# Odd layer of a hybrid decoder step: who casts the high halves of the input weights

**Profiler page.** The page is one execution under the profiler, slowest core; times in us unless marked ns, Lnnn a source line. Parts: engine busy times, 40 slices in busy tenths (PEclk is TensorE's granted clock), DMA queues, the critical chain, the costliest instruction groups (busy, mean ns, idle before and its releaser), DMA issues. The chain is left out here.

```text
span 841.1 us, 11552 instructions; the slowest of 8 cores (31.8 to 841.1 us)
## 1 busy us (share of the span) xinstructions
PE 783.6 (93%) x4444; PEld 620.6 (74%) x4444; DVE 491.7 (58%) x768; ACT 411.9 (49%) x652; POOL 191.2 (23%) x195
## 2 busy tenths in 40 slices
PE   4999999998999868997999998879999899998996
PEld 3878899776777767985666766758888688887872
DVE  5441212266455546997666665763334588999882
ACT  4541124575111344666444553542323458898890
POOL 2510000000222111433113222512000345656000
PEclk9999999999999988999999999989999999999999
DMA  8942223113122371001600000055221751231140
GB/s 285 311 69 58 58 75 110 67 38 117 61 76 85 121 226 49 15 13 49 203 2 1 1 2 1 1 182 169 101 78 48 204 136 50 72 80 51 50 177 29
DMA packets 69009, 74.02 MB, mean 88 GB/s; under 512 B 5442, under 2 KB 53714, under 8 KB 68946
## 3 DMA queue, kind: packets, MB, share of 16 engines
q1 hardware_dynamic: 64050, 66.32, 26.6%
q10 hardware_dynamic: 4896, 6.89, 2.3%
HBM read 58.23 MB, written 14.96 MB: 87 GB/s over the span
## 5 line engine op out<-in xcount | busy, mean ns | idle before, releaser
L786 PE MATMUL l_pz<-l_w_even_high,l_x_even_high 128*128 128x512 f32 (+2 forms) x256 | 95.8, 374 | 13.7 <-DVE l_w_even_low L197 12.6
L2815 PE MATMUL l_rg_u<-l_x_odd_high,l_rg_w_parts 128*128 128x512 f32 x320 | 103.4, 395 | 3.1 <-DVE l_x_odd_low L197 3.1
L786 PE MATMUL l_pz<-l_w_even_low,l_x_even_high 128*128 128x512 f32 (+2 forms) x256 | 93.2, 364 | 0.0
L786 PE MATMUL l_pz<-l_w_even_high,l_x_even_low 128*128 128x512 f32 (+2 forms) x256 | 92.8, 363 | 0.0
L989 PE MATMUL l_scores<-l_KT,l_QT 96*128 96x512 f32 (+3 forms) x192 | 74.5, 515 | 1.8 <-ACT l_KT L1141 1.8
L2815 PEld LDWEIGHTS l_rg_u<-l_x_odd_high,l_rg_w_parts 128*128 128x128 f32 x320 | 61.0, 191 | 16.9 <-DVE l_x_odd_low L197 3.7
L786 PEld LDWEIGHTS l_pz<-l_w_even_high,l_x_even_high 128*128 128x128 f32 x256 | 48.9, 191 | 23.8 <-DVE l_x_even_low L197 10.6
L1344 POOL TENSOR_SCALAR l_att_diag<-l_ident,l_att_rden 128x128 f32<-128x128 f32 x64 | 37.8, 605 | 118.5 <-DVE l_att_rden L1402 114.0
L2815 PE MATMUL l_rg_u<-l_x_odd_low,l_rg_w_parts 128*128 128x512 f32 x160 | 63.3, 395 | 0.0
L1363 ACT ACTIVATE l_pr<-l_scores,l_score_maxima 128x896 f32<-128x896 f32 (+7 forms) x64 | 47.0, 739 | 20.8 <-DVE l_score_maxima L1000 20.0
L197 DVE TENSOR_TENSOR l_w_even_low<-l_w_even,l_w_even_high 128x512 fp32r<-128x512 f32 (+2 forms) x40 | 23.4, 618 | 55.5 <-ACT l_w_even_high L192 55.5
(11 more groups left out here) (288 smaller groups left out, 1772.6 us busy)
## 6 DMA issues: line engine op xcount, KB each, us to landing
l_w_even<-in_w_in_even SPq DMA_DIRECT2D x24, 256.0 KB, 3.2
l_out_w_raw<-in_w_out_even SPq DMA_DIRECT2D x8, 512.0 KB, 5.4
l_out_res<-in_x_p SPq DMA_DIRECT2D x8, 512.0 KB, 4.8
mid_l_x_mid<-l_out_y SPq DMA_DIRECT2D x8, 512.0 KB, 2.9
l_out_w_raw<-in_w_in_odd SPq DMA_DIRECT2D x7, 512.0 KB, 4.6
l_qm<-in_x_p SPq DMA_DIRECT2D x6, 512.0 KB, 9.5
l_out_w_late<-in_w_out_odd SPq DMA_DIRECT2D x3, 1024.0 KB, 7.2
l_x_even_low_space<-mid_l_cqk SPq DMA_DIRECT2D x8, 320.0 KB, 5.5
```

The lines of the kernel that those rows point to most:

```text
L786: mm = pe.matmul(z[:, 0, 0:n], x[:, k, i * P:(i + 1) * P], w[:, m % PARTS, 0:n], start=(k == 0 and part == 0), stop=(k == KC - 1 and part ...
L2815: mm = pe.matmul(out, w[:, k, :], x[:, k, ts], start=(k == 0 and part == 0), stop=(k == KC - 1 and part == 2))
```

**Starting point.**

- Median of 3 runs: 843.7 us (840.32 to 883.2)
- Profiled run: 842.93 us
- Span of core 0, the slowest: 841.1 us
- Busy PE, PEld: 783.6 us (93%), 620.6 us (74%)
- Busy DVE, ACT, POOL: 491.7 us (58%), 411.9 us (49%), 191.2 us (23%)
- The odd layer on core 0: from about 658.6 us to the end

**Task.**

```python
def odd_layer(x, h0, conv_buf, ln, w_in, conv_w, conv_b, w_a, b_a, w_x, b_x, lam, w_out):
    u, gate = jnp.split(rmsnorm(x, ln) @ w_in, 2, axis=-1)
    full = jnp.concatenate([conv_buf.astype(u.dtype), u], axis=1)
    xc = conv_b
    for tap in range(CONV_W):
        xc = xc + full[:, tap:tap + T] * conv_w[tap]
    xb = xc.reshape(B, T, RNN_BLOCKS, RNN_BW)
    r = jax.nn.sigmoid((jnp.einsum('btnc,ncd->btnd', xb, w_a).reshape(B, T, D_RNN) + b_a).astype(F32))
    i = jax.nn.sigmoid((jnp.einsum('btnc,ncd->btnd', xb, w_x).reshape(B, T, D_RNN) + b_x).astype(F32))
    log_a = -LRU_C * r * jax.nn.softplus(-lam.astype(F32))
    a = jnp.exp(log_a)
    b = jnp.sqrt(-jnp.expm1(2.0 * log_a)) * (i * xc.astype(F32))
    _, h = lax.associative_scan(_lru_combine, (a, b), axis=1)
    y = (h.astype(x.dtype) * jax.nn.silu(gate)) @ w_out
    return x + y, h[:, -1].astype(x.dtype), new_buf
```

**Change tried.** For the u weights of blocks 1 to 9 the cast moves from GpSimd to ScalarE. A new function `input_w_high` casts block n's raw weights into part 0 and signals `w_high`; GpSimd waits for that and subtracts. ScalarE casts block 1 before `keep(0)`, block 2 before the loop, and block n + 2 in pass n, between `decay` and the second gate's tanh. The semaphore `w_high` was allocated before and not used. GpSimd keeps both steps for the RG gate matrices, and on the cores that split z both steps for its weights.

```diff
--- before.py
+++ after.py
@@ -3160,13 +3160,13 @@
 
             @block.gpsimd
             def _(pool):
-                def split(n, z, raw, raw_in, used, low):
+                def gate_split(n, raw, raw_in):
                     pool.wait_ge(raw_in, 16 * ((n + 1) // 2))
 
                     if n >= 2:
-                        pool.wait_ge(used, n - 1)
-                    step(pool, pool.tensor_copy(ws[n % 2][:, 2 * z], raw[:, :, :]))
-                    split_low(pool, ws[n % 2][:, 2 * z + 1], raw[:, :, :], ws[n % 2][:, 2 * z]).then_inc(low, 1)
+                        pool.wait_ge(z_made, n - 1)
+                    step(pool, pool.tensor_copy(ws[n % 2][:, 2], raw[:, :, :]))
+                    split_low(pool, ws[n % 2][:, 3], raw[:, :, :], ws[n % 2][:, 2]).then_inc(z_low, 1)
 
                 def split_gates(n):
                     step(pool, pool.tensor_copy(wax_h[:, n], wax[:, n]))
@@ -3174,12 +3174,13 @@
 
                 step = c.pool_steps
                 for n in range(1, RB):
-                    split(n, 0, wu[n % 2], wu_in[n % 2], u_made, w_low)
+                    pool.wait_ge(w_high, n)
+                    split_low(pool, ws[n % 2][:, 1], wu[n % 2][:, :, :], ws[n % 2][:, 0]).then_inc(w_low, 1)
                     if n == 1:
                         pool.wait_ge(gate_w_in, 32)
                     split_gates(n - 1)
                     if split_gate:
-                        split(n, 1, wg[n % 2], wg_in[n % 2], z_made, z_low)
+                        gate_split(n, wg[n % 2], wg_in[n % 2])
 
             @block.tensor
             def _(pe):
@@ -3368,6 +3369,12 @@
                         act.wait_ge(g_made, 2 * J * n)
                     split_high(act, xch[:, :], xc[:, n % 2, :]).then_inc(c_high, 1)
 
+                def input_w_high(n):
+                    act.wait_ge(wu_in[n % 2], 16 * ((n + 1) // 2))
+                    if n >= 2:
+                        act.wait_ge(u_made, n - 1)
+                    split_high(act, ws[n % 2][:, 0], wu[n % 2][:, :, :]).then_inc(w_high, 1)
+
                 def open_z(g):
                     blocks = groups[g]
                     act.wait_ge(z_made, blocks[-1] + 1)
@@ -3376,8 +3383,10 @@
                     at = slice(0, len(blocks) * own)
                     act.activation(sg[:, g % 2, at], pz[:, g % 2, at], ACT.Tanh, scale=0.5).then_inc(z_opened, 1)
 
+                input_w_high(1)
                 keep(0)
                 high(0)
+                input_w_high(2)
                 for n in range(1, RB):
                     m = n - 1
                     keep(n)
@@ -3385,6 +3394,8 @@
                     if m == 0:
                         act.wait_ge(rated, 1)
                     decay(m)
+                    if n + 2 < RB:
+                        input_w_high(n + 2)
                     opened(m, 1)
                     if n < LAST:
                         high(n)
```

**Estimate beforehand.** Core 0 was taken to be bound by TensorE, which lost 4.1 us around block 6 to a late VectorE low half and the clock; 2.0 would remain, so 842.9 - 2.1 = 840.8 us, range 837.3 to 845.7.

**Effect.** Run time stayed within half a per cent, down by 0.37%.

| | before | after |
|---|---|---|
| Median | 843.7 us (840.25 to 883.2, 5 runs) | 839.07 us (838.04 to 858.14, 5 runs) |
| Profiled run | 842.93 us | 838.04 us |
| Span of core 0 | 841.1 us | 836.1 us |
| Busy DVE, ACT, POOL on core 0 | 491.7, 411.9, 191.2 us | 478.1, 419.1, 169.3 us |

The changed kernel takes 0.9963 of the time before, 95% interval 0.9945 to 0.9982: 3.1 us less, between 1.5 and 4.6. The forecast was 840.8 us and 2.1 us less; the time is inside the range of 837.3 to 845.7.

What follows compares the result with a forecast made beforehand.

Steps and rivals of the forecast that it cites:

- The loss before: TensorE at block 6: a 2.3 us wait for VectorE's low half plus 1.8 us of fallen clock, 4.1 us in all.
- Price of the cast for VectorE, 0.7 us: Each GpSimd cast costs VectorE 0.7 us, so moving it lowers GpSimd's cost per block from 3.0 to about 2.3 us.
- The estimate by shares of GpSimd's own time: Alternative price of the cast on VectorE: 0.9 us of the 3.0, leaving 2.1 us per block.
- Contention after, c: GpSimd's moved subtraction delays VectorE's mix and low half by 0 to 2.3 us; 1.6 taken, the full 2.3 for block 6.
- ScalarE's 13.9 us with the cast: ScalarE's passes 4 to 7 need 12.9 us alone and 13.9 with the cast, 0.17 us over the cadence each.
- Block 6 late by 1.1 us and half a fall of the clock: After the change, TensorE still waits 1.1 us for block 6's low half and loses 0.9 us of clock, 2.0 in all.
- cleared away entirely: Rival, chance 0.2: c nearer 1 and block 6's low half in time; gain 4.1 us, 838.8 us.
- ScalarE's casts free, no table load, DMAs and the start at nothing: ScalarE's casts load no table and are free in passes with gate products; later weight loads and the layer's start cost nothing.
- Stall kept or only moved: Rival, chance 0.2: TensorE's wait stays about 2 us and the clock falls as before; 842.9 us, give or take 1.
- Slower: Rival, chance 0.15: subtraction over mix and low half, c above 2.2 us, TensorE waits in blocks 4 to 7; 845.7 us.

Runs made afterwards that it cites:

- the first experiment: Changed kernel, but ScalarE casts only blocks 1 and 2 and GpSimd casts blocks 3 to 9: 1.0010 of the kernel before, blocks 4 to 9 in 71.23 us.
- the early kernel: Changed kernel with ScalarE's cast right behind `keep(n)` instead of behind decay: 0.9964 of the kernel before, blocks 4 to 9 in 68.85 us.
- the kernel with four casts: Changed kernel, but ScalarE casts only blocks 6 to 9 and GpSimd blocks 1 to 5: 0.9965 of the kernel before, blocks 4 to 9 in 69.13 us.
- the sixth experiment: Changed kernel with GpSimd also casting each block again before subtracting: 1.0016 of the kernel before, blocks 4 to 9 in 73.93 us.
- the seventh: Changed kernel with ScalarE's cast right behind `keep(n)` and GpSimd's own cast added before its subtraction: 0.9997 of the kernel before, blocks 4 to 9 in 71.98 us.
- the fifth experiment: Changed kernel with ScalarE's cast behind `high(n)`, after the second gate's tanh: 0.9998 of the kernel before, median 839.55 us, blocks 4 to 9 in 68.14 us.

**Why the prediction was right, and where it was off.**

The direction, the size within a factor of two and the cause held; the step that says how late block 6 would still be, and what the clock would then cost, did not.

- **The loss before.** A wait of 2.3 us, the same in three traces of the old weight path (2.30, 2.31, 2.31), is shown. The 1.8 us of clock behind it I took as part of every run; without the fall, as in the first experiment, 4 to 9 took 71.23 us, so the fall is worth 72.77 - 71.23 = 1.5 us and it does not always come. Five cadences are 68.65 us, so core 0 loses 4.1 us with the fall and 2.6 without: "all that core 0 loses, 4.1 us" is the upper case.

- **Price of the cast for VectorE, 0.7 us.** Right for work that lies over the convolution, more elsewhere. The stretches of passes 4 to 7 (VectorE's busy time is the third figure behind the length) of the kernel before, the early kernel and the early kernel with GpSimd's cast, then of the changed kernel and the changed kernel with GpSimd's cast:

```profile
726.75:785.79 59.04, 56.74 (x241) 46.13 (x240) 57.47 (x36) 52.19 (x63) 33.10 (x16) 0.97 0.20 54
...
725.11:780.65 55.54, 55.54 (x243) 45.33 (x242) 54.60 (x35) 55.08 (x66) 23.46 (x12) 1.00 0.19 57
...
727.57:786.06 58.49, 55.99 (x242) 45.00 (x241) 57.58 (x35) 55.33 (x66) 29.81 (x16) 1.00 0.20 55
...
725.31:780.66 55.35, 55.20 (x241) 44.91 (x240) 51.50 (x35) 54.98 (x66) 22.58 (x12) 1.00 0.20 58
...
725.05:785.24 60.19, 57.30 (x241) 45.95 (x240) 56.02 (x36) 55.78 (x66) 29.47 (x16) 0.97 0.22 59
```

  Undisturbed, the four passes would be 4 x 11.01 and the 0.68 + 0.17 + 0.69 of pass 5, 45.6. GpSimd thus cost VectorE (57.5 - 45.6)/4 = 3.0 us a pass before and 9.0/4 = 2.25 in the early kernel: 0.7 less, leaving the 2.3 of the sum. Adding the cast back cost 0.75 us a pass there and (56.0 - 51.5)/4 = 1.1 in the changed kernel, where it lies under mix and low half. Each is one trace. The estimate by shares of GpSimd's own time had 0.9. The GPSIMD Engine Reference of the Trainium skill (section 8, Key points) has the two engines share their SBUF interfaces when VectorE has two SBUF inputs; the low half of 3.31 us at 749.83 and the convolution of 5.97 us at 756.08, shown above, agree.

- **Contention after, c.** Total 2.3 in pass 6 was about right (mix 2.99 - 1.22, low half 0.08, and the product behind), but the sum set all of it ahead of the low half's end. Measured there: 1.77 + 0.08 = 1.85. Over the four passes VectorE is busy 51.5 us in the changed kernel, 1.5 us of contention each, because part of the subtraction falls where VectorE waits for the tanh.

- **ScalarE's 13.9 us with the cast.** Too long. The cast adds 0.96 from start to start, and without it the pass needs 13.71 - 0.96 = 12.75 us, not 12.9: an instruction that waits for nothing starts about 0.1 us before the one in front has ended (the cast at 760.01, the exp of 1.23 at 758.88), which the sum had not counted at the tanh. Passes 6 and 7 took 13.71 us, under the cadence of 13.73. Pass 6 began 27.93 us after pass 4 (753.24 - 725.31), not 28.4.

- **Block 6 late by 1.1 us and half a fall of the clock: the step that failed.** These two terms, 0.47 and 0.45 us too long, account for 0.9 of it. It was late by 0.15, and in no kernel without a wait over 0.2 us did the clock fall in the loop. What was to cost 2.0 us after the change cost about 0.4. By its traces the case that came is the rival "cleared away entirely", to which I gave 0.2, though not by its condition: c was not near 1. The gain of 2.1 us falls short of the 3.1 measured for this. That 3.1 still lies in the forecast's 1 to 3.5 is in part luck: the sum left 2.0 us in the loop that were not there, and it counted a fall of the clock behind the old wait as certain, which the first experiment's loop, with the same wait, ran without.

- **ScalarE's casts free, no table load, DMAs and the start at nothing.** Nearly so: GpSimd's nine subtractions waited for ScalarE alone (79.3 us), and its only wait for a load was one of 1.0 us for gate weights at the layer's start; the first subtraction ended at 664.10 + 2.39 = 666.5; and the kernel with four casts is as quick as the one with nine. The cast is a link of the chain into block 6's wait, so it is not quite free, but it can cost no more than these 0.15 us.

- **"Stall kept or only moved".** Its argument was that the subtraction was the cost all along. It is the larger cost (2.25 of the 3.0 us), and still beside the point: the early kernel keeps it on the convolution and gains all. **"Slower"** needed c over 2.2. With the cast under mix and low half as well (the sixth experiment) that was so: two waits, the clock fallen behind the second, 4 to 9 in 73.9 us against 72.8. The mechanism is real, and the cast is what would have set it off.

**What to carry to other kernels.**

An engine that is 20% busy can set the time through another engine's durations. Here VectorE had 11.0 us of work in a cadence of 13.73; GpSimd's 3.0 us of interference brought it to 14, over the cadence, and 2.3 brings it to 13.3, under it. So compare the disturbed busy time with the cadence, and look first for shared work that another engine can do in idle time. By the rows, a pipeline that falls behind a little in each pass pays only where it meets something extra (here the outputs of four blocks), so the wait stands far from its cause; no run here took the outputs away to test that part.

Look at more than one trace for a gain of a few us: two single traces showed 5.0 us, and most of 1.1 us of that was the clock at one spot.

**What was not expected of the hardware.**

TensorE's clock fell behind one wait and not behind another of the same length. After 2.30, 2.31, 2.38 and 1.83 us of wait for a low half it fell (0.90, 0.89, 0.89, 0.89 granted in the pass behind), after 2.31 in the first experiment and 1.76 in the seventh it did not. At the layer's start, behind a wait of 3.06 us in every kernel, it stayed at 1.00 in three traces and fell to the 1.2 GHz level in the nine others (0.80 or 0.81 granted over the layer's start in eight, 0.66 in one). What decides is not shown.

A GpSimd instruction costs VectorE's smallest operations as many us as its largest: a copy of 128x4 took 2.19 us under a subtraction and 0.17 without, the mix 2.99 us and not 1.22. The rows look as if the engines took turns by whole instructions. Before, the copy ended at 758.41 + 2.19 = 760.60, when the subtraction did (756.31 + 4.26 = 760.57); the low half beside the cast of 768.05 to 769.09 ended at 770.16, 1.07 us behind it; after, the mix ended at 765.23, 1.09 us behind the subtraction's end at 764.14. In the other direction that cast's subtraction, 3.23 us long and not 2.39, ended 2.23 us behind the low half. That VectorE pays for the rest of the GpSimd instruction that it meets is thus read from a few rows; no run isolates it.

And where the interference falls decides how much of it is paid: GpSimd's subtraction and gate steps, the same work, cost VectorE 2.25 us a pass over the convolution, 1.5 from the tanh wait on, and (48.4 - 45.6)/4 = 0.7 in the fifth experiment, where they fell behind the low half. The time did not follow, as TensorE had at most 0.15 us of wait left to lose at 2.25.
